# Attention on one key tile per head, with the division moved behind the weighted sum

**Profiler page.** One profiled execution on the slowest core, in us unless ns is written; L12 is line 12 of the kernel. 1 busy time (PEld: TensorE's weight loads), 2 busy tenths in 40 slices (PEclk: granted clock), 3 DMA queues, 4 the chain that ended last, 5 costly groups with the idle time before them and its releaser, 6 DMA issues.

```text
span 1660.2 us, 21714 instructions
## 1 busy us (share of the span) xinstructions
PE 1339.0 (81%) x7043; PEld 780.1 (47%) x7044; DVE 578.1 (35%) x1551; ACT 372.9 (22%) x859; POOL 306.2 (18%) x713
## 2 busy tenths in 40 slices
PE   5989989868984788888499899886799377788881
PEld 4767545424463344444277664543345344344440
DVE  2272687321134111111525537851112511111115
ACT  4242123423110111111314312352402011011112
POOL 0000510000001333333100034100000033333340
PEclk9999999878975999999799899998798599999996
DMA  5210120442074898996531012024114779978744
GB/s 203 90 35 26 59 77 1 140 140 89 13 284 170 342 395 349 407 407 269 180 106 60 23 54 85 1 77 159 57 76 163 291 282 408 380 297 344 293 185 177
DMA packets 98613, 298.52 MB, mean 180 GB/s; under 512 B 13198, under 2 KB 29934, under 8 KB 98162
## 3 DMA queue, kind: packets, MB, share of 16 engines
q1 hardware_dynamic: 85138, 272.62, 43.7%
q0 software_dynamic: 13408, 25.04, 4.1%
HBM read 289.37 MB, written 27.09 MB: 191 GB/s over the span
## 4 chain that ended last, share of the span: by engine, by line
PE 55%; DMA 21%; DVE 12%; issue 6%; ACT 4%; POOL 2%; SPq 1%; POOLq 1%; DVEq 0%; ACTq 0%
DMA ra<-h_rows,slot_now 18%; PE bank L1546 14%; PE bank L1810 9%; PE bank L1868 5%; PE bank L1879 3%; PE bank L1850 3%; PE bank L1755 2%; PE bank L1744 2%; PE bank L1572 2%; PE bank L1743 2%; PE bank L1823 2%; PE bank L1637 1%; PE bank L1687 1%; PE bank L1691 1%; DVE x L1488 1%
## 5 line engine op out<-in xcount | busy, mean ns | idle before, releaser
L1546 PE MATMUL bank<-ra,rb 128*128 128x288 f32 (+1 forms) x896 | 227.0, 416 | 1.9 <-ACT ra L720 1.9
L1546 PEld LDWEIGHTS bank<-ra,rb 128*128 128x128 f32 (+1 forms) x896 | 171.4, 193 | 53.7 <-issue 2.8
L1481 DVE COPY rb<-bank 128x512 f32<-128x512 f32 x71 | 49.1, 691 | 214.9 <-DMA y_rows<-rb,home_now 158.5
L974 ACT ACTIVATE rb<-bank 128x128 f32<-128x128 f32 x71 | 19.7, 277 | 416.4 <-PE bank L1868 416.4
L1850 PE MATMUL bank<-cst,ra 128*128 128x128 f32 x292 | 49.3, 293 | 74.9 <-DMA ra<-h_rows,slot_now 74.8
L1868 PE MATMUL bank<-rg,rb 128*64 128x256 f32 x768 | 92.2, 395 | 8.0 <-issue 5.0
L1475 DVE TENSOR_TENSOR rb<-rb,bank 128x128 f32<-128x128 f32 x71 | 20.4, 288 | 203.4 <-ACT rb L974 203.4
L1879 PE MATMUL bank<-re,rb 128*64 128x512 f32 x296 | 78.7, 657 | 14.2 <-DVE rb L1477 14.2
L1868 PE MATMUL bank<-re,rb 128*64 128x256 f32 x736 | 84.4, 382 | 2.6 <-issue 1.0
L681 POOL DMA_INDIRECT ra<-h_rows,slot_now x73 | 77.0, 1055 | 39.7 <-issue 39.7
L1868 PEld LDWEIGHTS bank<-rg,rb 128*64 128x64 f32 x768 | 56.5, 142 | 52.6 <-issue 28.3
(11 more groups left out here) (355 smaller groups left out, 2152.8 us busy)
## 6 DMA issues: line engine op xcount, KB each, us to landing
rg<-in_w_moe SPq DMA_DIRECT2D x24, 2048.0 KB, 11.0
re<-in_w_moe SPq DMA_DIRECT2D x20, 2048.0 KB, 12.0
re<-in_w_moe SPq DMA_DIRECT2D x30, 1024.0 KB, 14.4
rg<-in_cache SPq DMA_DIRECT2D x128, 192.0 KB, 3.5
rg<-in_w_moe SPq DMA_DIRECT2D x24, 1024.0 KB, 13.6
rf<-in_w_moe SPq DMA_DIRECT2D x10, 2048.0 KB, 12.1
ra<-in_w_moe SPq DMA_DIRECT2D x10, 2048.0 KB, 13.0
rb<-in_win SPq DMA_DIRECT2D x28, 512.0 KB, 3.6
```

The lines of the kernel that those rows point to most:

```text
L1481: V.tensor_copy(ysb, bank[5][:, :]).then_inc(S["y_ready"], 1)
L1546: ins = mm(bk[:mrows, 0:HALF], win[:, n % 4, k, :mrows], hT[:, k, cols], start=k == 0, stop=k == KT - 1)
```

**Old kernel.**

| what | us |
|---|---|
| median of 3 runs (lowest, highest) | 1,659.18 (1,658.97, 1,660.56) |
| profiled execution, its own time | 1,662.03 |
| its span, first to last instruction | 1,660.2 |
| PE busy | 1,339.0 (81%) |
| DVE busy | 578.1 (35%) |
| ACT busy | 372.9 (22%) |
| POOL busy | 306.2 (18%) |

**Reference program.**

```
q = (rmsnorm(c_q, q_norm_g) @ w_uq).reshape(B, S, 8, 64 + 32)
q_nope, q_pe = q[..., :64], rope(q[..., 64:], pos)
q_abs = einsum('bshn,rhn->bshr', q_nope, w_uk)
ckv, kpe = rmsnorm(c_kv, kv_norm_g), rope(k_pe, pos)
s = (einsum('bqhr,bkr->bhqk', q_abs, ckv) + einsum('bqhr,bkr->bhqk', q_pe, kpe)) * 96 ** -0.5
p = softmax(where(k_pos <= q_pos, s, -inf))
o_lat = einsum('bhqk,bkr->bqhr', p, ckv)
out_b = einsum('bshr,rhv->bshv', o_lat, w_uv)
```

**Change tried.** The scores of a head now take one matmul over 128 rows instead of two over 128 and 32. For even heads the rows are 64 plain query features, 32 rotary products with the cosine and 32 with the sine; for odd heads the same in reverse order. Queries ("q", hd, h) are made in that layout, and VectorE multiplies each by a table of ones, cosines and sines and by SCALE. The matching keys lie in kt: w_uk is applied to the latent (("kn", p), a pair of heads at a time, copied by key_rows), and the rotary keys, spread to all partitions by a matmul with sel (("kr", h)), are copied in by GpSimd.

Values are likewise up-projected before the weighting (("v", t) into vt), so that the absorbed prompt queries, ctok for prompt tokens and the up-projection behind the loop go away; absorbed queries remain for the samples and are made in step 1.

Probabilities are no longer divided. One reciprocal per pair of heads inverts eight sums; eight matmuls ("rs") of the inverse sums, read with a stride of zero, against the identity spread them over partitions; ScalarE copies them to spread, and VectorE multiplies the pair's weighted sum ("pv", now per pair, 20 matmuls of 128 columns in two column halves) by them. The scaling of the maximum goes into the reduction (negate).

gmsk (now eight buffers), ktok, gsout and spread lie in rb and in parts of two other regions, and wout[0], which also goes to rb, is loaded after the last ("pv", 3). State products fall on steps 0, 1, 2, 4 and 6, "inter" on step 7, the offsets on steps 8 to 19 and 21 to 24, and GN_STEP on 26.

```
+STATE_STEPS = (0, 1, 2, 4, 6)
+INTER_STEP = STATE_STEPS[-1] + 1
+DP_STEPS = [INTER_STEP + 1 + d + d // 12 for d in range(CH)]
...
-    if s > ahead and (s - ahead) % 4 == 0:
-        yield ("pv", (s - ahead) // 4 - 1)
+    if s > ahead and (s - ahead) % 8 == 0:
+        yield ("pv", (s - ahead) // 8 - 1)
+        yield ("rs", (s - ahead) // 8 - 1)
...
-                sp.dma_start(wout[0], wo_rows[:, :, 0:512]).then_inc(wout_in[0], 16)
                 take(sp, L, ("inter", 2))
...
+                    if p == 2:
+                        after(sp, L, ("pv", 3))
+                        sp.dma_start(wout[0], wo_rows[:, :, 0:512]).then_inc(wout_in[0], 16)
...
+                for h in range(2):
+                    after(pool, L, ("kr", h))
+                for e in range(2):
+                    rows = slice(NOPE * (1 - e), NOPE * (2 - e))
...
+                    for hd in range(e, HEADS, 2):
+                        last = nc.gpsimd.tensor_copy(kt[rows, hd, :], kpeT[rows, 0:SEQ])
...
+                        for hd in range(HEADS):
                             for h, cols in enumerate(halves):
-                                rope_add(L, ("pe", g, h), ("rot", g, h), h, cols, qpe[:, g, cols], "qpe_ready")
+                                bk = take(dve, L, ("q", hd, h))
+                                give(V.scalar_tensor_tensor(qt[:, hd, cols], bk[:, 0:HALF], SCALE,
+                                                            turn_by[hd % 2][:, cols], ALU.mult, ALU.mult),
+                                     ("q", hd, h))
...
-                        link(V.tensor_reduce(sm[:, 70 + b2:71 + b2], bk[:, 0:n], AX_X, ALU.max))
-                        V.tensor_scalar(sm[:, 72 + b2:73 + b2], sm[:, 70 + b2:71 + b2], -SCALE, None, ALU.mult) \
+                        V.tensor_reduce(peaks[:, s % 16:s % 16 + 1], bk[:, 0:n], AX_X, ALU.max, negate=True) \
                             .then_inc(S["max_ready"], 1)
...
-                        link(V.reciprocal(sm[:, 76 + b2:77 + b2], sm[:, 74 + b2:75 + b2]))
-                        V.tensor_scalar(prob[:, b2, 0:n], prob[:, b2, 0:n], sm[:, 76 + b2:77 + b2], None, ALU.mult) \
-                            .then_inc(S["prob_ready"], 1)
...
+                        V.reciprocal(rsums[:, at:at + 8], sums[:, at:at + 8]).then_inc(S["rs_ready"], 1)
+                    if s >= 10 and (s - 2) % 8 == 0:
+                        p = (s - 2) // 8 - 1
+                        bk = take(dve, L, ("pv", p))
+                        after(dve, L, ("rs", p))
+                        give(V.tensor_tensor(outB[:, p, 0:SEQ], bk[:, :], spread, ALU.mult), ("pv", p))
...
+                        for p in range(4):
+                            bk = begin(pe, L, ("kn", p))
+                            done(mm(bk[:, :], uk[:, p * P:(p + 1) * P], ckvT[:, 0:SEQ], start=True, stop=True), ("kn", p))
...
-                            mm(bk[:, 0:n], qa[:, hd, q], ckvT[:, 0:n], start=True, stop=False)
-                            mm(bk[:, 0:n], qpe[g, hd // 4, q], kpeT[g, 0:n], start=False, stop=False)
+                            mm(bk[:, 0:n], qt[:, hd, i * P:n], kt[:, hd, 0:n], start=True, stop=False)
...
+                        elif kind == "rs":
+                            pe.wait_ge(S["rs_ready"], 4 * L + hd + 1)
...
+                                    ins = mm(bk[VH * n:VH * (n + 1), i * P:(i + 1) * P],
+                                             rsums[:, c:c + 1].to_broadcast([P, VH]), ident, start=True, stop=True)
...
+                            for i in range(4):
+                                for j in range(i + 1):
+                                    for n in (2 * hd, 2 * hd + 1):
+                                        ins = mm(bk[VH * (n % 2):VH * (n % 2 + 1), i * P:(i + 1) * P],
+                                                 vt[:, j, n * VH:(n + 1) * VH], pT[n % 3][:, i * (i + 1) // 2 + j, :],
+                                                 start=j == 0, stop=j == i)
```

More of the change, by code:

```diff
@@ L182, in psum_plan @@
                  "values": [("sp", p, k) for k in range(3)] + [("sv", p)], "turn": [("svt", p)]}[kind]
-    keys += [("uv", jj) for jj in range(4)] + [("uvs",)]
+    keys += [("uvs",)]
     keys += [("osum", k, h) for k in range(3) for h in range(2)]
@@ L295, in hybrid_step @@
         svs = cut(rf, 3600, 2, P)
+        uk = cut(rg, 10816, HEADS * NOPE)
         outC = gtmp
@@ L420, in x_done, with key_rows @@
                 eng.wait_ge(S["combined"], TT * (n // 2 - 1) + t + 1)
[L422 to L430, removed]
+        def key_rows(eng, copy, L, p):
+            bk, key = take(eng, L, ("kn", p)), ("kn", p)
+            copy(kt[0:NOPE, 2 * p, :], bk[0:NOPE, :])
+            give(copy(kt[NOPE:P, 2 * p + 1, :], bk[NOPE:P, :]), key)
         @block.sync
@@ L808, in _ @@
                               *[(("kvsum", h), rsq[:, 1, cols], P, "lnexp") for h, cols in enumerate(halves)])
-                        act.wait_ge(S["kpe_ready"], 2 * (L + 1))
-                        for g in range(1, 4):
-                            last = copy(kpeT[32 * g:32 * g + 32, :], kpeT[0:32, :])
-                        last.then_inc(S["kperep"], 1)
+                        for h, cols in enumerate(halves):
+                            bk = take(act, L, ("kr", h))
+                            give(copy(kpeT[:, cols], bk[:, 0:HALF]), ("kr", h))
                         act.wait_ge(S["coef_ready"], 2 * L + 2)
@@ L942, in _ @@
                 sample_out(3)
-                for jj in range(4):
-                    bk = take(act, L, ("uv", jj))
-                    give(copy(outB[:, jj, 0:SEQ], bk[:, :]), ("uv", jj))
                 act.wait_ge(S["out_b"], L + 1)
-                after(act, L, ("uv", 3))
+                for p in range(4):
+                    after(act, L, ("pv", p))
                 for k in range(8):
@@ L1561, in _ @@
                             done(mm(bk[:, 0:HALF], ones, sq[:, 2, cols], start=True, stop=True), ("kvsum", h))
+                        for h, cols in enumerate(halves):
+                            after(pe, L, ("z", Z_PE, h))
+                            bk = begin(pe, L, ("kr", h))
+                            done(mm(bk[:, 0:HALF], sel[0:2 * ROPE, :], kpeT[0:2 * ROPE, cols], start=True, stop=True),
+                                 ("kr", h))
                         gate_products(0)
@@ L1751, in _ @@
                         else:
                             for i in range(4):
[L1753 to L1760 removed]
+                                after(pe, L, ("v", i))
@@ new lines, in _ @@
+                                after(pe, L, ("pt", 2 * hd, i))
+                                after(pe, L, ("pt", 2 * hd + 1, i))
+                            for i in range(4):
+                                for j in range(i + 1):
[3 more added lines that the diff above has]
+                                                 start=j == 0, stop=j == i)
@@ L1763, in _ @@
                     if s == SAMPLE_STEP:
+                        for e in range(2):
+                            after(pe, L, ("qa", e))
+                            after(pe, L, ("qp", e))
+                            after(pe, L, ("kr", e))
+                        after(pe, L, ("ctok",))
                         sample_scores(0)
@@ L1775, in _ @@
                     {"scores": sample_scores, "values": sample_values, "turn": sample_turn}[kind](p)
-                pe.wait_ge(S["uv_in"], 16 * (L + 1))
-                for jj in range(4):
-                    bk = begin(pe, L, ("uv", jj))
-                    for hh in range(2):
-                        hd = 2 * jj + hh
-                        after(pe, L, ("pv", hd))
-                        ins = mm(bk[64 * hh:64 * hh + 64, :], uv[:, hd * VH:(hd + 1) * VH], qa[:, hd, :],
-                                 start=True, stop=True)
-                    done(ins, ("uv", jj))
                 for p in range(4):
```

302 lines of the change are left out of this document (142 added, 160 removed).

**Predicted.** It took the time as a sum of stages with different limits, VectorE and TensorE waiting for each other in the loop's second part. Terms of -33.3 us a layer, -66.6 for both, gave 1,593 us; range 1,571 to 1,625.

**After the run.** The kernel now needs 3.1% less time.

The changed kernel takes 1,611.74 us (median of 4 runs, 1,609.71 to 1,614.39) where the kernel before took 1,659.87 on the same chip: a ratio of 0.969, 95% interval 0.963 to 0.975. The forecast of 1,593 us is 19 us too low, inside its range. That closeness is in part luck: it hides two errors of opposite sign, each larger than the 19 us. The profiled execution has a span of 1,609.5 us against 1,660.2.

A forecast was written before the change was run, and what follows sets the result against it.

The forecast's parts named there:

- query block and start: Before the loop: absorbed queries, latent transposes and TensorE's pause go, key matmuls come; -13.2 us a layer, bounds -10 and -15.
- loop, first part: Loop start with the state products: no gain at 28 us, but eight steps done and not six.
- loop, second part: Loop's GLA offsets: 72 us with VectorE the bound; -9.5 in this layer, -6 in the other, mean -8.
- loop, third part: Loop's last steps: fewer second score matmuls and cheaper value products; -9 of 44.7 us, bounds -2 and -15.
- up-projection and pages: Behind the loop: the up-projection goes, -3.6 us; sample pages nearer to their use, +0.5.
- The 0.3 us that I added for constants and weights: Whole kernel: larger constants and the extra 256 KB of weights cost some 0.3 us.
- 5.5 allowed for the scores behind VectorE's state chain: Loop's first part: scores now also wait for VectorE's state chain, 5.5 us allowed.
- The two waits at VectorE's products with spread: Loop's second part, steps 10 and 18: VectorE waits at ("pv", p), about 3.8 us each.
- the rival "more than that": Loop: VectorE nearly without idle time (60), third part 30; 10 to 13 us more a layer, about 1,571 us; 11%.
- Clock: the rival: Loop's second and third part at a mean clock of about 0.6: loop gains nothing, 1,625 us; 15%.
- The third sign: Behind the loop: the prediction is wrong if sample pages come later than the scores that read them.
- The rival about moved weights: Behind the loop: moved output weights collide with the last pages, 7.7 us a layer, 1,609 us; 4%.

The follow-up runs named there:

- pause_kept: Changed kernel plus one wait: TensorE stands behind the four ("kn", p) matmuls until VectorE has saved the second recurrence; 1,637.4 us, ratio 0.983.
- the order: Changed kernel with pair 1's sample values put ahead of pair 2's scores behind the loop, page-number reads left in place; 1,581.7 us, ratio 0.950.
- weights_last: Changed kernel with the first half of the output weights loaded behind the last page set, with the second half; 1,612.3 us, ratio 0.968.
- the read-ahead: Changed kernel with SyncE reading pair 2's page numbers together with pair 1's, while it waits for out_c; 1,591.8 us, ratio 0.957.
- a second queue: Changed kernel with pair 2's page numbers read early and GpSimd issuing the second half of page sets 1 to 3; 1,582.2 us, ratio 0.950.
- the same order with the read-ahead: Kernel before the change, with pair 2's page numbers read early and pair 1's sample values ahead of pair 2's scores; 1,667.1 us, ratio 1.001.

**Why the prediction was right, and where its steps were wrong.**

Layer one, in us, by the prediction's terms (up to the first score, at 180.7 before and 169.1 after; the three parts of the loop, the first from that score on; behind it up to ("uvs",)):

| step | predicted | measured |
|---|---|---|
| query block and start | -13.2 | -11.7 |
| loop, first part | 0 | -3.3 (26.7 to 23.4) |
| loop, second part | -8 | -15.3 (81.5 to 66.2) |
| loop, third part | -9 | -10.8 (44.7 to 33.9) |
| up-projection and pages | -3.1 | +12 |

*Query block: right.* From the first query to the first score it is 72.3 us against 86.5 in both layers, so -14.2. ("kr", h) takes back 1.2, priced at 1.0; in layer one the block starts another 1.4 us later, from before 60 us (0 to 1.6 in the other runs of the changed kernel and its variants). The 0.3 us that I added for constants and weights is not seen by itself in any run. pause_kept shows that the pause reached the end whole, with its clock.

*Loop: right in mechanism, mis-sized.* In the first part I worked out 25 us with no waits and took 28, with 5.5 allowed for the scores behind VectorE's state chain. That allowance was the error: TensorE is busy in all 23.4 us, each state product 0.99 to 1.00. In the second part VectorE's sum of work was right (55.44 us busy, 56.8 predicted). TensorE's was 52.40 and not 55, as five heads at 43.7 / 16 less two pairs at 3.5 are 6.7 and not "some 5" (72.8 - 13.8 - 6.7 is 52.3). The idle time was the larger error: I kept 15 us, and 10.8 remained. The two waits at VectorE's products with spread are there (3.08 and 2.20 us in this part, 3.8 predicted):

```profile
205.85 0.69 DVE L1314 TENSOR_TENSOR re<-bank,rb 128x512 f32<-128x512 f32 x1 [3.08 <-ACT rb L939]
...
244.26 0.69 DVE L1314 TENSOR_TENSOR re<-bank,rb 128x512 f32<-128x512 f32 x1 [2.20 <-ACT rb L939]
...
258.65 0.15 DVE L1330 COPY sm<-sm 128x1 f32<-128x1 f32 x1
...
262.36 0.69 DVE L1314 TENSOR_TENSOR re<-bank,rb 128x512 f32<-128x512 f32 x1 [3.09 <-ACT rb L939]
```

What shrank is VectorE's waiting for scores. In the same part, before and after (us in all, times, longest; the first wait of each lies partly ahead of the part):

```profile
DVE sm L1308 <- PE bank L1745: 16.5, 8, 6.0
```

```profile
DVE sm L1303 <- PE bank L1741: 6.4, 3, 4.2
```

Inside the part that is 12.5 us before and 2.8 after; with the second score matmul back it is 14.0. The part's 66.2 us lie in the middle between the forecast (72) and the rival "more than that" (60). The accumulation ends 91 us after the last projection and the loop 125, where I had named 101 and 137.

*Clock: the rival did not come.* The loop's parts are granted 1.00, 0.95 and 0.85, no lower than before. The Trainium skill's rule on groups that cycle through PSUM banks ("TensorE: Matmul & The Clock Gate", section "A second HAM failure mode: psum-queue depth-cycling"), by which that rival would have been the likeliest, is not borne out in the loop.

*Behind the loop: the step that failed.* "The pages of sample pair 1 and 2 follow out_c and the first sample values, nearer to their use than before: +0.5." The third sign that I had named for being wrong, "if the sample pages come later than the scores that read them", came in both layers. I compared single events (out_c, the first values) with their use, and not the chain between them on SyncE's queue. The sixteen page-number reads stand in it, which I had not priced at all; before they lay under a wait for the first sample values. The shorter loop brought TensorE to pair 2's scores sooner than SyncE could follow: out_c to those scores is 23 us for TensorE and 30.7 for SyncE. Of the 12.3 us that the stretch is longer, TensorE's idle time has 7.7 (the new wait is 7.8) and its busy time 4.6: 40.1 us against 35.5, although the up-projection is gone, at a granted clock of 0.62 against 0.75 in the same stretch before (333.6 to 383.5). Pair 2's scores, behind the wait, take 8.7 us where pair 1's take 4.8. With the reads moved 20.6 us come back, with the order 30.7, both layers together. The rival about moved weights was wrong, as weights_last shows.

So -29.4 in the loop instead of -17, and +12 behind it instead of -3.1; another 2.6 us goes to the sums of squares behind ("uvs",), 11.00 us at the lower clock against 8.38. Layer two has -14.2 up to the first score, -25.7 in the loop, +11.0 behind it and 1.9 for the stretch from ("uvs",) to the output projection; what the change does not touch is 2.3 us longer in all. But for rounding these sum to the 50.7 us between the two spans. Over both layers the loop gave 21 us more than forecast, and the work behind it took 29.5 more: without the first error the time would have been some 1,633 us by this sum, outside the range of 1,571 to 1,625. That the time came inside is luck as far as the mechanism behind the loop goes.

One reading of the earlier trace rows was off without harm: the matmuls between 113.07 and 128.8 are 9.2 us and not "about 7"; the sum takes the whole 15.7.

**What to carry to other kernels.**

When a change shortens a stage, follow each in-order queue that feeds the next stage from its first release to its last landing, and count every instruction on it, register reads too: the queue's own length does not shrink with the stage. A wait of TensorE for such a queue is mended more cheaply by putting other ready work ahead of it than by a faster queue, as one changed order brought here 30 us, as much as the read-ahead and a second queue together. It is not free: in the kernel before, the same order with the read-ahead traded the one page wait for waits for VectorE, and brought nothing. And where two engines wait for each other, sum what each is busy and expect the idle time to shrink too when both lose work.

**What the hardware showed unexpectedly.**

A short wait was followed by a loss much longer than itself. With the read-ahead, TensorE waits 1.32 us ahead of pair 2's scores in layer one and not at all in layer two. The rows of those scores:

```profile
300.10:308.40 8.30, 8.30 (x27) 1.81 (x27) 2.49 (x5) 0.92 (x4) 0.00 (x0) 0.52 0.50 174
...
1070.20:1074.70 4.50, 4.50 (x26) 1.14 (x26) 2.49 (x8) 1.74 (x6) 0.00 (x0) 1.00 0.99 349
```

The granted clock is 0.52 after the wait, near the lower of its two levels (1.2 and 2.4 GHz), and 1.00 without it. The kernel with two queues shows the same pair: 1.63 us of waiting and then 8.6 for these scores in layer one, no wait and 4.7 in layer two. The whole stretch behind the loop is, with the read-ahead, 55.7 us in the one layer and 46.1 in the other; that the wait alone makes this difference is only argued.

VectorE was slower beside GpSimd's eight copies into kt (6.24 us, from 83.85): three convolution steps of 512 columns took 1.02, 0.99 and 0.99 us, where the same steps took 0.75 before, and the small step behind the last copy took 0.27 (0.28 before). In layer two it is the same (1.01, 0.99, 0.99). VectorE's next reciprocal starts 2 us later (91.24 and not 89.26). TensorE did not feel it: its query block has no idle time.

```profile
86.47 1.02 DVE L1059 SCALAR_TENSOR_TENSOR rf<-rf,vec 128x512 f32<-128x512 f32 x1
...
90.56 0.27 DVE L1061 SCALAR_TENSOR_TENSOR rf<-rf,vec 128x64 f32<-128x64 f32 x1
```
